# The product of gate and value in the channel mixers of a two-layer decoder, computed by GpSimd instead of VectorE

## The chip, the cores and the metric

The kernel runs on one core of one Trainium2 chip. The metric is the device time of one execution in microseconds (us). The engines of the core are TensorE (PE in the profile, its weight loads PEld), VectorE (DVE), ScalarE (ACT), GpSimd (POOL) and SyncE (SP), which here issues nearly all DMAs. Each engine runs its own queue in order; they meet only at semaphores.

## The reference, cut to what matters

Two layers, each a token mixer (block attention in the first, retention in the second) and a channel mixer, with a residual and a layer norm behind each. 256 tokens, 2048 features, everything in float32. The channel mixer is the part touched here; FFN_DIM is 5632:

```python
def conv_ffn(x, w_in, conv_w, conv_b, w_out):
    u = jnp.einsum('bsd,df->bsf', x, w_in)                 # 2048 -> 2 * 5632
    up = jnp.pad(u, ((0, 0), (CONV_WIDTH - 1, 0), (0, 0)))
    c = conv_b + up[:, 0:S] * conv_w[0]
    for j in range(1, CONV_WIDTH):                         # causal, width 3
        c = c + up[:, j:j + S] * conv_w[j]
    g, val = jnp.split(c, 2, axis=-1)
    return jnp.einsum('bsf,fd->bsd', jax.nn.gelu(g) * val, w_out)
```

## The kernel before, in words

**Products in parts.** Each float32 operand is split in a high part, rounded to the type fp32r that TensorE multiplies, and a low part, the rest. A product is the sum of three matmuls (high by high, high by low, low by high). So every chunk of weights takes three steps before it is used: SyncE loads it to `raw`; ScalarE rounds it to `w_hi` (helper `copy`, line 668); VectorE subtracts to `w_lo` (`split_chunk`, line 961).

**The ring.** A chunk is 256 rows by 512 columns of a weight (128 partitions x 1024 values). `raw`, `w_hi` and `w_lo` have four slots. When TensorE has finished chunk c (semaphore `products`), ScalarE rounds chunk c + 4 to the same slot, and VectorE makes its low part (`lo_ready`), for which TensorE waits ahead of chunk c + 4. The new load to `raw` is issued behind `lo_ready`. The helper `stream` on ScalarE and on VectorE writes out this sequence for the chunks of a product; other work is put into it by hand: `slots[s]` runs after the wait for chunk s and before that chunk's successor (s + 4) is rounded or split, `behind[s]` after it.

**The channel mixer** (`ffn` on each engine, twice in the program) goes over 11 steps of 512 gate features and 512 value features. A step has two products of 8 chunks, on TensorE in `wide_product`: for the gate into the PSUM banks `acc_ab`, for the value into `acc_cm`. A chunk of these is 8 pairs of a 512-column and a 256-column matmul (lines 435, 438). While TensorE is at the next step's gate product, the value just computed is worked on:
- ScalarE copies the sums out to `conv_u` (at the last chunk of the product before), and at slot 0 begins `conv_v` with the bias and the last tap (`value_start`, line 818).
- VectorE, at slot 1, adds the other taps, 8 instructions (`conv_taps`, line 1240, semaphore `conv_tap`), then multiplies `conv_v` by the gate `conv_g`, on which ScalarE has done the GELU one product earlier (line 1253, semaphore `gated`), and only then splits chunk 5.
- ScalarE, at slot 2, waits for `gated` and rounds `conv_v` to the hidden block `hid_hi` (`round_hidden`), then rounds chunk 6.
- VectorE, at slot 3, makes `hid_lo` (`low_hidden`, line 1259), then splits chunk 7.

Of the 11 steps the first and the last are written out, nine are a loop (`Fori`). The last step's value is worked on during the first chunks of the output product, which reads all of `hid_hi` and `hid_lo`.

**GpSimd** does nothing in the channel mixers. It has the square roots of the layer norms (`ln_rsqrt(n)`, an add and a pow of 128x1 for each token tile, lines 935 and 938) and of the retention's group norms (lines 949 and 951), in the order of the program.

Of the kernel before, what the change touches and what calls it, by code (L numbers as in the profile page):

```python
# [24 lines left out]
ALU = mybir.AluOpType  # L25
# [20 lines left out]
FSTEPS = F // COLS  # L46
# [85 lines left out]
def build_trunk(nc, x, x_by_feature, weights, attn_tab, causal, ident_in, ret_tab, decay_tab, conv_in, ln_g, ln_b, out):  # L132
    with ExitStack() as ctx:
# [3 lines left out]
        def sem(name):  # L137
            return ctx.enter_context(nc.semaphore(name))
# [36 lines left out]
        def views(start, *parts):  # L175

            size = word * (2 * FT * SEQ if start == arena_at else 2 * D)
            got, at = [], 0
            for name, shape, dt in parts:
                got.append(nc.alloc_sbuf_tensor_at(name, shape, dt, offset=start + at))  # L180
                at += word * int(np.prod(shape[1:]))
            assert at <= size, (name, at)
            return got

        ln_gain, ln_bias = views(side_at, ("ln_gain", [P, D], F32), ("ln_bias", [P, D], F32))
        conv_u, conv_g, conv_v = views(side_at, ("conv_u", [P, 4, SEQ], F32), ("conv_g", [P, 4, SEQ], F32),
                                       ("conv_v", [P, 4, SEQ], F32))
# [47 lines left out]
        def merged(*slots):  # L235
# [28 lines left out]
        conv_copied, conv_start, conv_tap, gelu_done, gated, hid_hi_done, hid_ready = (  # L264
            sem("conv_copied"), sem("conv_start"), sem("conv_tap"), sem("gelu_done"), sem("gated"), sem("hid_hi_done"),
            sem("hid_ready"))
# [25 lines left out]
        @block.sync  # L292
        def _(sp):
            def load(s, chunk):
                sp.dma_start(raw[:, s], weights[chunk]).then_inc(raw_in[s], 16)

            def load_x(q):
                sp.dma_start(x_t[:, X_LOADS[q]], x_by_feature[:, X_LOADS[q]]).then_inc(x_in[q], 16)

            def load_half(s, k, signal):  # L300
                sp.dma_start(raw[:, s, k], weights[s, :, k]).then_inc(signal, 16)

            load_half(0, 0, half0_in)
            load_half(0, 1, raw_in[0])
            load_x(2)
            load_half(1, 0, half1_in)
            load_half(1, 1, raw_in[1])
            for s in range(2, RING):
                load_x(1 + s)
                load(s, s)  # L310
            for q in range(1 + RING, len(X_LOADS)):
                load_x(q)
            with sp.Fori(0, TURNS - 1) as i:
                for s in range(RING):

                    sp.wait_ge(lo_ready, RING * i + (s + 1))
                    sp.dma_start(raw[:, s], weights[bass.ds(RING * i + (RING + s), 1)].rearrange(
                        "a p k n -> p (a k) n")).then_inc(raw_in[s], 16)
            for i in range(0, len(STORES), 2):
                store(sp, i)  # L320
# [609 lines left out]
        @block.gpsimd  # L930
        def _(pool):
            def ln_rsqrt(n):
                for t in range(TT):
                    pool.wait_ge(ln_mean, TT * n + t + 1)
                    pool.tensor_tensor(ln_ve[:, t:t + 1], ln_mv[:, t, 1:2], eps_tile[:, t:t + 1],
                                       ALU.add).then_inc(ln_eps, 1)
                    pool.wait_ge(ln_eps, TT * n + t + 1)
                    pool.tensor_tensor(ln_rstd[:, t:t + 1], ln_ve[:, t:t + 1], neg_half[:, t:t + 1],
                                       ALU.pow).then_inc(ln_scale, 1)

            pool.memset(idle_tile[:].bitcast(F32), 0.0).then_inc(idle_set, 1)
            pool.memset(neg_half[:], -0.5).then_inc(half_set, 1)
            pool.memset(eps_tile[:], EPS).then_inc(half_set, 1)
            pool.wait_ge(half_set, 2)
            for n in range(2):
                ln_rsqrt(n)
            with pool.Fori(0, RHEADS) as hd:
                pool.wait_ge(gn_mean, TT * hd + TT)
                pool.tensor_tensor(gn_ve[:], gn_mv[:, :, 1], eps_tile[:], ALU.add).then_inc(gn_eps, 1)
                pool.wait_ge(gn_eps, hd + 1)  # L950
                pool.tensor_tensor(gn_rstd[:], gn_ve[:], neg_half[:], ALU.pow).then_inc(gn_scale, 1)
            for n in range(2, 4):
                ln_rsqrt(n)


        @block.vector
        def _(dve):
# [273 lines left out]
            def conv_taps(layer, occ, feature, dst):  # L1231

                for column, shift in ((2, 1), (1, 2)):
                    for f in range(4):
                        par = conv_par[:, layer, bass.ds(feature + f, 1), column:column + 1]
                        if shift == 1:
                            dve.wait_ge(conv_start, 4 * occ + f + 1)
                        else:
                            dve.wait_ge(conv_tap, 8 * occ + f + 1)
                        dve.scalar_tensor_tensor(out=dst[:, f, shift:SEQ], in0=conv_u[:, f, 0:SEQ - shift],  # L1240
                                                 scalar=par.rearrange("p a b -> p (a b)"), in1=dst[:, f, shift:SEQ],
                                                 op0=ALU.mult, op1=ALU.add).then_inc(conv_tap, 1)

            def ffn(layer, q_in, n_in, nc_in, q_out, n_out, nb_out, last):
                def gate_taps(i):
                    conv_taps(layer, 2 * (FSTEPS * layer + i), 4 * i, conv_g)

                def value_taps(i):
                    n = FSTEPS * layer + i
                    conv_taps(layer, 2 * n + 1, FT + 4 * i, conv_v)  # L1250
                    dve.wait_ge(conv_tap, 16 * n + 16)
                    dve.wait_ge(gelu_done, n + 1)
                    dve.tensor_tensor(conv_v[:], conv_v[:], conv_g[:], ALU.mult).then_inc(gated, 1)

                def low_hidden(i):
                    n = FSTEPS * layer + i
                    dve.wait_ge(hid_hi_done, n + 1)
                    c = bass.ds(4 * i, 4)
                    dve.tensor_tensor(hid_lo[:, c, :], conv_v[:], hid_hi[:, c, :].bitcast(F32),
                                      ALU.subtract).then_inc(hid_ready, 1)  # L1260

                def gate_sum(i):
                    return {XCH - 1: [lambda: conv_sum(acc_ab, 2 * (FSTEPS * layer + i), a_free)]}

                def value_block(i):
                    return {1: [lambda: gate_taps(i)],
                            XCH - 1: [lambda: conv_sum(acc_cm, 2 * (FSTEPS * layer + i) + 1, c_free)]}

                def behind_value(i):
                    return {1: [lambda: value_taps(i)], 3: [lambda: low_hidden(i)]}  # L1270

                stream(q_in, RING, then=WIDE)
                stream(q_in + 1, XCH, {2: [lambda: gate_taps(0)], XCH - 1: [
                    lambda: conv_sum(acc_cm, 2 * FSTEPS * layer + 1, c_free)]}, place=WIDE, then=WIDE)
                stream(q_in + 1 + XQ, XCH, merged(behind_value(0), gate_sum(1)), place=WIDE, then=WIDE)
                with dve.Fori(0, FSTEPS - 2) as i:
                    turn = q_in + 1 + 2 * XQ + 2 * XQ * i
                    stream(turn, XCH, value_block(i + 1), place=WIDE, then=WIDE)
                    stream(turn + XQ, XCH, merged(behind_value(i + 1), gate_sum(i + 2)), place=WIDE,
                           then=WIDE)  # L1280
                stream(q_out - XQ, XCH, value_block(FSTEPS - 1), place=WIDE, then=TOKENS)


                stage = 2 * layer + 2
                stream(q_out, HCH, merged(behind_value(FSTEPS - 1), {
                    HCH - 1: [lambda: residual(stage, 0, acc_a, a_free, n_out)]}))
                stream(q_out, HCH, {HCH - 1: [lambda: residual(stage, 1, acc_b, b_free, nb_out)]}, at=HCH)
                stream(q_out + OQ, HCH, {HCH - 1: [lambda: residual(stage, 2, acc_a, a_free, n_out + 1)]})
                if last:
                    stream(q_out + OQ, HCH - 2 * RING, behind=early_slots(4, HCH), at=HCH, early_at=EARLY_FROM[4][1])  # L1290
                    last_layer_norm(stage)
                else:
                    stream(q_out + OQ, HCH - RING, behind=early_slots(2, HCH), at=HCH, early_at=EARLY_FROM[2][1])
                    layer_norm(stage, Q_RET)
# [181 lines left out]
```

## Time and profile before

| what | value |
|---|---|
| median of 3 runs | 2578.63 us (2578.56 to 2578.81) |
| span of the profiled execution | 2576.9 us |
| TensorE busy, matmul / weight load | 2562.3 us (99%) / 2235.9 us (87%) |
| VectorE busy | 1605.3 us (62%), 1814 instructions |
| ScalarE busy | 1201.0 us (47%) |
| GpSimd busy | 15.9 us (1%), 39 instructions |
| granted TensorE clock, mean | 0.999 of full |
| DMA | 496.01 MB, 192 GB/s over the span |
| w_lo, line 961 | 894 instructions of 1223 ns |
| gate times value, line 1253 | 22 instructions of 1226 ns |

The span lies 1.7 us below the median of the runs. Busy times are shares of the whole program; the matmuls follow one another with hardly a gap, and the two engines that prepare weights have idle time between chunks. A time line row gives start and duration in us from the span's start, then engine, line, operation and tiles, the number of instructions merged in it, and in brackets the idle time ahead of it with what ended it.

### The profile page before, as it was taken

To read this page: it belongs to the slowest core of one execution; us is meant where nothing else is said; L and a number is where in the kernel's file an instruction comes from. 1 tells how busy PE (TensorE), PEld (TensorE's weight loads), DVE (VectorE), ACT (ScalarE), POOL (GpSimd) and SP (SyncE) were. 2 spreads that over 40 slices of the span, in tenths; PEclk is the share of its full clock that TensorE was granted. 3 is DMA by queue.
4 is the path that set the end of the run, shared out by engine and by line. 5 is a ranking of instruction groups with operands and counts; after the bars stand their busy time and mean duration, and the time that the engine had idled before them with its cause. 6 is when DMAs were issued, how large, how long until landed. Compare 5 with 4: busy or idle time off the path is not lost.

```text
span 2576.9 us, 40503 instructions
## 1 busy us (share of the span) xinstructions
PE 2562.3 (99%) x14334; PEld 2235.9 (87%) x14334; DVE 1605.3 (62%) x1814; ACT 1201.0 (47%) x1349; POOL 15.9 (1%) x39
## 2 busy tenths in 40 slices
PE   9999999999999999999999999999999999999998
PEld 8999888888888888888888888888888888888887
DVE  6666667667666644565555565555766667675455
ACT  4444445555555533434444344443455555554332
POOL 0000000000000000000000000000000000000000
PEclk9999999999999999999999999999999999999999
DMA  8554574555555666655555555566555555556554
GB/s 278 177 174 165 183 243 151 197 186 199 188 195 195 221 207 193 216 180 180 180 180 178 187 179 179 180 221 195 171 196 186 198 187 196 187 198 237 193 189 154
DMA packets 142027, 496.01 MB, mean 192 GB/s; under 512 B 15616, under 2 KB 17920, under 8 KB 141952
## 3 DMA queue, kind: packets, MB, share of 16 engines
q1 hardware_dynamic: 133344, 481.22, 56.3%
q10 hardware_dynamic: 8608, 13.73, 1.6%
q8 instruction: 53, 0.87, 0.1%
q14 instruction: 22, 0.18, 0.0%
HBM read 492.80 MB, written 2.10 MB: 192 GB/s over the span
## 4 chain that ended last, share of the span: by engine, by line
PE 99%; DVE 0%; DMA 0%; SPq 0%; POOL 0%; issue 0%; ACT 0%; DVEq 0%; POOLq 0%; ACTq 0%
PE acc_cm L435 12%; PE acc_ab L331 12%; PE acc_ab L334 12%; PE acc_ab L333 12%; PE acc_ab L435 11%; PE acc_cm L438 6%; PE acc_ab L438 6%; PE acc_ab L345 4%; PE acc_ab L348 4%; PE acc_ab L347 4%; PE acc_cm L331 3%; PE acc_cm L333 3%; PE acc_cm L334 3%; PE acc_cm L489 0%; PE acc_cm L619 0%; DMA raw<-in_weights_dram 0%
## 5 line engine op out<-in xcount | busy, mean ns | idle before, releaser
L961 DVE TENSOR_TENSOR w_lo<-raw,w_hi 128x1024 fp32r<-128x1024 f32 x894 | 1083.3, 1223 | 782.2 <-ACT w_hi L668 779.1
L668 ACT ACTIVATE w_hi<-raw 128x1024 fp32r<-128x1024 f32 (+1 forms) x898 | 935.5, 1054 | 857.7 <-PE acc_ab L334 448.3
L435 PE MATMUL acc_cm<-x_parts,w_hi 128*128 128x512 f32 x1408 | 480.1, 389 | 0.0
L435 PE MATMUL acc_ab<-x_parts,w_hi 128*128 128x512 f32 x1280 | 436.2, 389 | 0.0
L438 PE MATMUL acc_cm<-x_parts,w_lo 128*128 128x256 f32 x1408 | 389.2, 276 | 0.0
L438 PE MATMUL acc_ab<-x_parts,w_lo 128*128 128x256 f32 x1280 | 353.8, 276 | 0.0
L435 PEld LDWEIGHTS acc_cm<-x_parts,w_hi 128*128 128x128 f32 x1408 | 264.3, 188 | 54.9
L345 PE MATMUL acc_ab<-x_parts,w_hi 128*128 128x256 f32 x1020 | 284.9, 279 | 2.5 <-DVE w_lo L961 1.5
L435 PEld LDWEIGHTS acc_ab<-x_parts,w_hi 128*128 128x128 f32 x1280 | 240.3, 188 | 50.0
L348 PE MATMUL acc_ab<-x_parts,w_lo 128*128 128x256 f32 x1020 | 282.3, 277 | 0.0
L347 PE MATMUL acc_ab<-x_parts,w_hi 128*128 128x256 f32 x1020 | 282.2, 277 | 0.0
L331 PE MATMUL acc_ab<-w_hi,hid_hi 128*128 128x512 f32 x684 | 266.4, 390 | 0.0
L333 PE MATMUL acc_ab<-w_lo,hid_hi 128*128 128x512 f32 x684 | 266.4, 389 | 0.0
L334 PE MATMUL acc_ab<-w_hi,hid_lo 128*128 128x512 f32 x684 | 266.3, 389 | 0.0
L438 PEld LDWEIGHTS acc_cm<-x_parts,w_lo 128*128 128x128 f32 x1408 | 264.5, 188 | 0.1
L438 PEld LDWEIGHTS acc_ab<-x_parts,w_lo 128*128 128x128 f32 x1280 | 240.4, 188 | 0.0
L345 PEld LDWEIGHTS acc_ab<-x_parts,w_hi 128*128 128x128 f32 x1020 | 191.6, 188 | 3.5 <-issue 1.7
L347 PEld LDWEIGHTS acc_ab<-x_parts,w_hi 128*128 128x128 f32 x1020 | 191.7, 188 | 0.4
L348 PEld LDWEIGHTS acc_ab<-x_parts,w_lo 128*128 128x128 f32 x1020 | 191.6, 188 | 0.0
L331 PE MATMUL acc_cm<-w_hi,x_parts 128*128 128x512 f32 x384 | 152.1, 396 | 0.0
L334 PEld LDWEIGHTS acc_ab<-w_hi,hid_lo 128*128 128x128 f32 x684 | 128.5, 188 | 26.8
L333 PEld LDWEIGHTS acc_ab<-w_lo,hid_hi 128*128 128x128 f32 x684 | 128.5, 188 | 26.5
(153 smaller groups left out, 2959.7 us busy)
## 6 DMA issues: line engine op xcount, KB each, us to landing
raw<-in_weights_dram SPq DMA_DIRECT2D x910, 512.0 KB, 4.1
ln_gain<-in_ln_g_dram ACTq DMA_DIRECT2D x16, 256.0 KB, 4.6
ln_bias<-in_ln_b_dram ACTq DMA_DIRECT2D x16, 256.0 KB, 5.9
h<-in_x_dram ACTq DMA_DIRECT2D x4, 512.0 KB, 7.3
x_t<-in_x_by_feature_dram SPq DMA_DIRECT2D x7, 256.0 KB, 8.3
raw<-in_weights_dram SPq DMA_DIRECT2D x4, 256.0 KB, 4.3
decay_sb<-in_decay_tab_dram ACTq DMA_DIRECT2D x1, 1024.0 KB, 8.5
out_dram<-h SPq DMA_DIRECT2D x4, 256.0 KB, 2.5
```

The lines of the kernel that those rows point to most:

```text
L331: pe.matmul(o, xh[:, kt + k, c], wh[:, k], start=first and k == 0, stop=False, skip_group_check=True)
L333: pe.matmul(o, xh[:, kt + k, c], wl[:, k], start=False, stop=False, skip_group_check=True)
L334: done = pe.matmul(o, xl[:, kt + k, c], wh[:, k], start=False, stop=True, skip_group_check=True)
L345: pe.matmul(o, wh[:, k, c], xh[:, kt, :], start=first and f % 2 == 0, stop=False, skip_group_check=True)
L347: pe.matmul(o, wh[:, k, c], xl[:, kt, :], start=False, stop=False, skip_group_check=True)
L348: last = pe.matmul(o, wl[:, k, c], xh[:, kt, :], start=False, stop=True, skip_group_check=True)
L435: pe.matmul(acc[:, f], wh[:, k, c], x_parts[:, CK * s + k].rearrange("p a n -> p (a n)"), start=s == 0 and k == 0, stop=False, skip_group_ ...
L438: last = pe.matmul(acc[:, f, SEQ:2 * SEQ], wl[:, k, c], x_hi[:, CK * s + k, :], start=False, stop=True, skip_group_check=True)
L668: return act.activation(o, i, ACT.Copy)
L961: dve.tensor_tensor(wl, raw[:, at % RING], wh.bitcast(F32), ALU.subtract).then_inc(lo_ready, 1)
```

## The change

The multiply leaves `value_taps` on VectorE, with its two waits. GpSimd gets it, in a function `gate_value` with the same two waits, in two loops of 11: one between the first and the second layer norm's roots, one between the third's and the fourth's.

```diff
-            for n in range(2):
-                ln_rsqrt(n)
+
+            def gate_value(n):
+                pool.wait_ge(conv_tap, 16 * n + 16)
+                pool.wait_ge(gelu_done, n + 1)
+                pool.tensor_tensor(conv_v[:], conv_v[:], conv_g[:], ALU.mult).then_inc(gated, 1)
+
+            ln_rsqrt(0)
+            with pool.Fori(0, FSTEPS) as i:
+                gate_value(i)
+            ln_rsqrt(1)
...
-            for n in range(2, 4):
-                ln_rsqrt(n)
+            ln_rsqrt(2)
+            with pool.Fori(0, FSTEPS) as i:
+                gate_value(FSTEPS + i)
+            ln_rsqrt(3)
...
                 def value_taps(i):
                     n = FSTEPS * layer + i
                     conv_taps(layer, 2 * n + 1, FT + 4 * i, conv_v)
-                    dve.wait_ge(conv_tap, 16 * n + 16)
-                    dve.wait_ge(gelu_done, n + 1)
-                    dve.tensor_tensor(conv_v[:], conv_v[:], conv_g[:], ALU.mult).then_inc(gated, 1)
```

The order of instructions on VectorE, in the first step of the first channel mixer, from chunk 4's low part to the low parts of the chunks after `hid_lo`. Before:

```order
L961 TENSOR_TENSOR w_lo<-raw,w_hi 128x1024 [waits hi_ready,products]
L1240 SCALAR_TENSOR_TENSOR conv_v<-conv_u,conv_par,conv_v 128x255 [waits conv_start,products]
L1240 SCALAR_TENSOR_TENSOR conv_v<-conv_u,conv_par,conv_v 128x255 [waits conv_start] x3
L1240 SCALAR_TENSOR_TENSOR conv_v<-conv_u,conv_par,conv_v 128x254 [waits conv_tap] x4
L1253 TENSOR_TENSOR conv_v<-conv_v,conv_g 128x1024 [waits gelu_done,conv_tap]
L961 TENSOR_TENSOR w_lo<-raw,w_hi 128x1024 [waits hi_ready]
L961 TENSOR_TENSOR w_lo<-raw,w_hi 128x1024 [waits hi_ready,products]
L1259 TENSOR_TENSOR hid_lo<-conv_v,hid_hi 128x1024 [waits hid_hi_done,products]
```

And now, with the lines of the changed file:

```order
L971 TENSOR_TENSOR w_lo<-raw,w_hi 128x1024 [waits hi_ready,products]
L1250 SCALAR_TENSOR_TENSOR conv_v<-conv_u,conv_par,conv_v 128x255 [waits conv_start,products]
L1250 SCALAR_TENSOR_TENSOR conv_v<-conv_u,conv_par,conv_v 128x255 [waits conv_start] x3
L1250 SCALAR_TENSOR_TENSOR conv_v<-conv_u,conv_par,conv_v 128x254 [waits conv_tap] x4
L971 TENSOR_TENSOR w_lo<-raw,w_hi 128x1024 [waits hi_ready]
L971 TENSOR_TENSOR w_lo<-raw,w_hi 128x1024 [waits hi_ready,products]
L1266 TENSOR_TENSOR hid_lo<-conv_v,hid_hi 128x1024 [waits hid_hi_done,products]
```

The low part of chunk 5 now stands directly behind the last tap; the rest keeps its order. On GpSimd, between the roots of the first layer norm and those of the second, stands:

```order
 L938 TENSOR_TENSOR ln_rstd<-ln_ve,neg_half 128x1 [waits ln_eps]
+L952 UNCONDITIONAL_BRANCH
+L952 ISA
+L948 REGISTER_ALU [waits conv_tap]
+L949 TENSOR_TENSOR conv_v<-conv_v,conv_g 128x1024 [waits gelu_done]
+L952 REGISTER_ALU
+L952 COMPARE_AND_BRANCH
 L935 TENSOR_TENSOR ln_ve<-ln_mv,eps_tile 128x1 [waits ln_mean]
```

One multiply in the body of a loop was added there, and the same again ahead of the fourth layer norm's roots. TensorE, ScalarE and SyncE have the same instructions in the same order as before.

## Rows read from the trace of the kernel before

**Rows 1.** Waits; then busy us and clock by window, 410 to 900.

```profile
PE acc_ab L345 <- DVE w_lo L961: 1.5, 1, 1.5
...
ACT hid_hi L668 <- DVE conv_v L1253: 108.5, 22, 4.9
...
410.00:900.00 490.00, 490.00 (x2839) 432.07 (x2838) 333.07 (x399) 270.38 (x313) 0.00 (x0) 1.00 0.59 196
```

**Rows 2.** Time line of VectorE, one step in the loop, 564 to 590.

```profile
570.81 1.23 DVE L961 TENSOR_TENSOR w_lo<-raw,w_hi 128x1024 fp32r<-128x1024 f32 x1 [2.65 <-ACT w_hi L668]
571.96 3.24 DVE L1240 SCALAR_TENSOR_TENSOR conv_v<-conv_u,conv_par,conv_v 128x255 f32<-128x255 f32 x8
575.32 1.23 DVE L1253 TENSOR_TENSOR conv_v<-conv_v,conv_g 128x1024 f32<-128x1024 f32 x1
576.46 1.22 DVE L961 TENSOR_TENSOR w_lo<-raw,w_hi 128x1024 fp32r<-128x1024 f32 x1
578.71 1.23 DVE L961 TENSOR_TENSOR w_lo<-raw,w_hi 128x1024 fp32r<-128x1024 f32 x1 [1.04 <-ACT w_hi L668]
...
580.99 3.48 DVE L961 TENSOR_TENSOR w_lo<-raw,w_hi 128x1024 fp32r<-128x1024 f32 x3
```

**Rows 3.** Time line of ScalarE, same stretch.

```profile
564.74 1.03 ACT L668 ACTIVATE conv_u<-acc_cm 128x1024 f32<-128x1024 f32 x1 [1.66 <-PE acc_cm L438]
...
569.74 2.00 ACT L668 ACTIVATE w_hi<-raw 128x1024 fp32r<-128x1024 f32 x2
576.67 1.06 ACT L668 ACTIVATE hid_hi<-conv_v 128x1024 f32 x1 [4.94 <-DVE conv_v L1253]
577.64 2.94 ACT L668 ACTIVATE w_hi<-raw 128x1024 fp32r<-128x1024 f32 x3
...
586.50 1.03 ACT L668 ACTIVATE conv_u<-acc_ab 128x1024 f32<-128x1024 f32 x1 [1.66 <-PE acc_ab L438]
```

**Rows 4.** Time lines of TensorE's matmuls and weight loads, beginning of that gate product.

```profile
564.54 0.39 PE L435 MATMUL acc_ab<-x_parts,w_hi 128*128 128x512 f32 x1
...
564.43 0.19 PEld L435 LDWEIGHTS acc_ab<-x_parts,w_hi 128*128 128x128 f32 x1
```

**Rows 5.** Time lines of ScalarE and VectorE, first step, written outside the loop.

```profile
434.18 1.03 ACT L668 ACTIVATE conv_u<-acc_cm 128x1024 f32<-128x1024 f32 x1 [1.66 <-PE acc_cm L438]
...
445.59 1.22 DVE L961 TENSOR_TENSOR w_lo<-raw,w_hi 128x1024 fp32r<-128x1024 f32 x1
447.88 1.22 DVE L961 TENSOR_TENSOR w_lo<-raw,w_hi 128x1024 fp32r<-128x1024 f32 x1 [1.07 <-ACT w_hi L668]
```

**Rows 6.** By tile, GpSimd: ns min/median/max, first and last start, forms.

```profile
L941 POOL MEMSET idle_tile<- x1: 418/418/418, 0.7 to 0.7; 128x384 f32 x1
...
L935 POOL TENSOR_TENSOR ln_ve<-ln_mv,eps_tile x8: 189/190/685, 381.5 to 2568.6; 128x1 f32<-128x1 f32 x8
...
L949 POOL TENSOR_TENSOR gn_ve<-gn_mv,eps_tile x8: 192/195/195, 1187.2 to 1674.6; 128x2 f32<-128x2 f32 x8
```

**Rows 7.** Time lines of GpSimd and VectorE at layer norms, by time within each.

```profile
381.55 0.69 POOL L935 TENSOR_TENSOR ln_ve<-ln_mv,eps_tile 128x1 f32<-128x1 f32 x1 [380.32 <-DVE ln_mv L1112]
...
388.31 0.55 POOL L938 TENSOR_TENSOR ln_rstd<-ln_ve,neg_half 128x1 f32<-128x1 f32 x1
1105.19 0.19 POOL L935 TENSOR_TENSOR ln_ve<-ln_mv,eps_tile 128x1 f32<-128x1 f32 x1 [716.33 <-DVE ln_mv L1112]
1105.46 0.87 POOL L938 TENSOR_TENSOR ln_rstd<-ln_ve,neg_half 128x1 f32<-128x1 f32 x1
...
381.43 1.42 DVE L1118 SCALAR_TENSOR_TENSOR h<-h,ln_mv,ln_gain 128x512 f32<-128x512 f32 x2
...
387.88 0.63 DVE L997 TENSOR_TENSOR x_parts<-acc_cm,x_parts 128x512 fp32r<-128x512 f32 x1
...
1105.15 1.44 DVE L1118 SCALAR_TENSOR_TENSOR h<-h,ln_mv,ln_gain 128x512 f32<-128x512 f32 x2
```

**Rows 8.** Time lines of VectorE and TensorE at the start; busy us and clock, 10 to 20.

```profile
19.00 0.69 DVE L990 TENSOR_TENSOR x_parts<-x_t,x_parts 128x512 fp32r<-128x512 f32 x1
...
19.74 0.38 PE L345 MATMUL acc_ab<-x_parts,w_hi 128*128 128x256 f32 x1 [0.90 <-DVE x_parts L990]
...
10.00:20.00 10.00, 7.56 (x65) 7.19 (x64) 5.88 (x7) 5.73 (x8) 0.00 (x0) 1.00 0.98 376
```

In the window rows the columns are: the stretch, its length, busy us (and instructions) of PE, PEld, DVE, ACT and POOL, the granted clock as a share of full, the DMA's busy share, GB/s. In the waits they are: who waited for whom, us in total, times, the longest.

## The prediction

> **What bounds the kernel now.** I read the page's busy shares first, then who waited for whom, then the time lines of one step of the channel mixer. TensorE is busy for 2562.3 of 2576.9 us. It spends only a few us waiting, the longest wait at the start; in the 490 us of the first channel mixer that the table of windows shows it is busy for 490.00 at a clock of 1.00 [rows 1]. So nothing can be won there by unloading VectorE. At best the change is worth nothing. What can be lost is the lead that the two halves of each weight chunk have over TensorE, and this lead has to be measured chunk by chunk.
>
> A product in the mixers is 8 chunks. TensorE begins the gate product of the next step at 564.54 [rows 4]; ScalarE, released by the ends of products, copies out at 564.74 and 586.50 [rows 3], so a product takes 21.76 us and a chunk 2.72. Counting from 564.54, chunk 5 begins at 578.14, chunk 6 at 580.86, chunk 7 at 583.58. The weight load comes 0.11 before the matmul [rows 4], and a waiting TensorE begins 0.05 after the VectorE instruction that releases it has ended (19.00 + 0.69, then 19.74) [rows 8]. A chunk's w_lo must therefore be done 0.16 before the chunk's beginning.
>
> In that stretch VectorE's queue holds [rows 2]: w_lo of chunk 4 (570.81), the 8 taps of the value (571.96 to 575.20), the product of gate and value (575.32 to 576.55), w_lo of chunk 5 (576.46 to 577.68), then a wait, w_lo of chunk 6 (578.71 to 579.94), hid_lo, w_lo of chunk 7 (from 580.99, three in a row). ScalarE stands from 571.74 to 576.67 waiting for the product, rounds the hidden block (hid_hi), and only behind that rounds w_hi of chunk 6 from 577.64 [rows 3]. That wait is 108.5 us over 22 steps [rows 1]. So the product is on the road to chunk 6: product, hid_hi, w_hi 6, w_lo 6. **The leads** now are 578.14 - 0.16 - 577.68 = 0.30 us at chunk 5, 580.86 - 0.16 - 579.94 = 0.76 at chunk 6, 583.42 - 582.2 = 1.2 at chunk 7. TensorE's 99% hides that it has under one microsecond to spare here. The first and last step of each mixer, written outside the loop, have more at chunk 6: the copy at 434.18 puts the product's beginning at 433.98, chunk 6 at 450.30, and its w_lo is done at 449.10 [rows 5], a lead of 1.04; I take 1.0 for all four.
>
> **The change, part by part.** Removed from VectorE: 22 instructions of 1.23 us, 27 us, none of it on TensorE's path: 0. Chunk 5's w_lo moves up to the last tap's end, about 575.12 to 576.34, and its lead grows from 0.30 to 1.64.
>
> Added on GpSimd: 22 multiplies of 128x1024, each behind a wait for the taps and the GELU. Queued behind them on GpSimd are only the small norm instructions, due hundreds of us later, and GpSimd issues no DMA here: 0. The price G of one isn't in the trace. Its nearest rows are a memset of 384 columns in 418 ns and adds with two inputs of 1 and 2 columns in 190 and 195 ns [rows 6]. With about 0.1 us fixed, the memset writes a column in 0.84 ns. A multiply that does all its reading beside the writing would cost 0.19 + 1023 x 0.84 ns = 1.05 us, the low bound. By the step of 5 ns a column between the adds it would be 0.19 + 5.1 = 5.3 us, the high bound; that step is between tiny instructions, and I trust it less. If the two inputs are read one behind the other, each at 0.84 ns a column, G is 1.9; if the write takes its turn too, 2.8. I take about the middle, **2.3 us**. The Trainium skill, GPSIMD Engine Reference, 3.1 (Elementwise: side-by-side cycle accounting), gives 4497 ns for a two-input add of 2048 columns; half of it, as an estimate, is 2.25. No row here has that size, and by it the total below would be about one microsecond less.
>
> **When it can start.** GpSimd begins about 0.1 after the last tap, at 575.30. By then VectorE is 0.18 into w_lo of chunk 5, which reads two tiles in SBUF. Do the two engines disturb each other? The norm's rows say so [rows 7]. At 381.55, 0.12 after VectorE began two `center` instructions (both inputs in SBUF, 0.71 us each), GpSimd's add took 0.69 instead of 0.19 and ended at 382.24, just after the first center's end at 382.14. At 1105.46 the pow took 0.87 and ended 0.46 after the first center (1105.87); at 388.31, begun while VectorE's instruction of 387.88 read PSUM as one input, it took 0.55. So GpSimd waits for the end of a VectorE instruction with two SBUF inputs that has begun before it. The Trainium skill says this in SBUF: State Buffer, Who interferes with whom: the port pair is held for a whole instruction, and the later one is fully blocked. By that rule the multiply waits until 576.34; without it the total would be that of the fourth rival below. The trace agrees with the rule.
>
> The multiply then ends at 576.34 + 2.3 - 0.09 (the blocked add ended 0.10 after it was let in, of 0.19, so a little of the fixed part had been spent) = 578.55. ScalarE starts hid_hi 0.12 later, as now (576.55 to 576.67): 578.67, **2.00 us later than now**. Chunk 6's w_lo shifts by the same, against a lead of 0.76: TensorE stands for 1.24 us in a step of the loop, and for 1.00 in the four others. Chunk 7's w_lo shifts by 2.00 against 1.2 of its own and the 1.24 that TensorE has already lost: no second stall. After it ScalarE and VectorE catch up, since their leads widen to several us before the gate product ends, so that each step begins afresh and each pays again.
>
> **The sum:** 18 x 1.24 + 4 x 1.00 = 22.3 + 4.0 = 26.3 us. In general it is 22 G - 24.3 us above G = 1.3. The profiled execution spans 2576.9, the median of the runs is 2578.63; I keep the difference of 1.7 and forecast 2578.6 + 26.3 = 2604.9. For G of 1.9 it is 17.5 (2596.1), for 2.8 it is 37.3 (2615.9).
>
> **Rivals.**
> 1. GpSimd is cheap and the time does not move. If reading hides behind writing, G is 1.05, the multiply ends at 577.30, the shift is 0.75 and stays within the lead of 0.76: 2578.6. It decides at G = 1.1. For it speaks only the memset's rate; against it that the multiply has two inputs and the memset none. Chance 0.05, a fifth of that for a gain beyond 0.2%.
> 2. GpSimd is dear: G from 2.8 to 5.3, by the step between the small adds. 2616 to 2578.6 + 92.3 = 2671. The chain product, hid_hi, w_hi 6 would then be nearly everything that TensorE waits for. Chance 0.12.
> 3. GpSimd gets in first. At 1105.19, 0.04 after VectorE's beginning, the add took its plain 0.19 [rows 7]: so close, order is open. Then VectorE's w_lo of chunk 5 waits: it ends at 575.30 + G + 1.23 against 577.98, a stall of G - 1.45 = 0.85 in the loop. Outside it chunk 5 has a lead of 447.42 - 446.81 = 0.61 [rows 5] instead of 0.30, so the stall there is about 0.55. The product is only G - 1.25 late, so chunk 6 adds none. 18 x 0.85 + 4 x 0.55 = 17.5: 2596. Chance 0.12.
> 4. The engines don't block each other at this size. The multiply starts at 575.30, the shift is G - 1.25 = 1.05, the stall 0.29 in the loop and 0.05 outside: 5.4 us, 2584. Against it stand the rows above. Chance 0.06.
> 5. The stalls bring TensorE's clock down. If one chunk after each stall ran at 1.2 instead of 2.4 GHz, 22 x 2.72 = 60 us would come on top: 2664. But between 10 and 20 us TensorE is busy for only 7.56 of 10 us, with a stand of 0.90 ahead of 19.74, at a granted 1.00 [rows 8]. Chance 0.03.
> That the change doesn't do what it says is excluded by the order of instructions: one multiply in each of two loops on GpSimd, none on VectorE.
>
> **How the numbers follow.** The forecast has 0.62. For 8 in 10 I reach down to rival 4 (2584), which takes in rival 3, and up to G = 3.1 in rival 2 (22 x 3.1 - 24.3 = 43.9, so 2622.5), which gives 0.62 + 0.12 + 0.06 and a little. A measurement of this kernel can tell about 0.2%, 5.2 us, from no change. Slower by more: the forecast, rivals 2, 3 and 5 and half of rival 4, 0.92. Within: half of rival 4 and most of rival 1, 0.07. Faster: 0.01.
>
> **What would show it.** In the profile after: GpSimd's multiply with a duration of about 2.3 plus up to 1.04 of standing, beginning about 0.1 after the last tap; 22 waits of ScalarE for it of about 6.9 us each (4.9 + 2.0); 22 waits of TensorE for w_lo of about 1.2 us, each at the seventh chunk of a gate product and none elsewhere; busy TensorE lower than 99%; layer norms, attention and retention as before. The prediction is wrong if TensorE waits at the sixth chunk (rival 3), if the multiply is about 1 or over 3 us, or if TensorE has waits in the gate's half of a step.

## The result: 1.27% slower

The changed kernel takes 2611.72 us (median of 4 runs, 2610.14 to 2612.14) against 2578.6 us of the kernel before in the same measurements: a ratio of 1.0127, 95% interval 1.0112 to 1.0141. That is 33.1 us more. The profiled execution spans 2608.4 us against 2576.9, 31.5 more.

### The profile page after: what moved, and what is told of

Read it like the earlier page. It is cut to its first block, busy times and chain, and to the rows that moved or that the text cites. A ratio compares the mean times of both kernels' runs of the same rounds, so it can differ in the third digit from the quotient of the medians.

```text
span 2608.4 us, 40553 instructions
## 1 busy us (share of the span) xinstructions
PE 2574.7 (99%) x14334; PEld 2240.0 (86%) x14334; DVE 1578.5 (61%) x1792; ACT 1198.5 (46%) x1349; POOL 87.1 (3%) x61
## 4 chain that ended last, share of the span: by engine, by line
PE 86%; DVE 4%; ACT 3%; issue 3%; POOL 2%; DMA 1%; DVEq 1%; ACTq 0%; SPq 0%; POOLq 0%
PE acc_cm L435 12%; PE acc_ab L331 12%; PE acc_ab L333 12%; PE acc_ab L334 12%; PE acc_cm L438 6%; PE acc_ab L435 4%; PE acc_ab L345 4%; PE acc_ab L347 4%; PE acc_ab L348 4%; PE acc_cm L331 3%; PE acc_cm L334 3%; PE acc_cm L333 3%; POOL conv_v L949 2%; PE acc_ab L438 2%; DVE conv_v L1250 2%
## 5 line engine op out<-in xcount | busy, mean ns | idle before, releaser
L435 PE MATMUL acc_ab<-x_parts,w_hi 128*128 128x512 f32 x1280 | 441.7, 392 | 18.7 <-DVE w_lo L971 18.7
L331 PEld LDWEIGHTS acc_ab<-w_hi,hid_hi 128*128 128x128 f32 x684 | 128.4, 188 | 29.5 <-issue 2.8
```

The source lines that it names most:

```text
L331: pe.matmul(o, xh[:, kt + k, c], wh[:, k], start=first and k == 0, stop=False, skip_group_check=True)
L435: pe.matmul(acc[:, f], wh[:, k, c], x_parts[:, CK * s + k].rearrange("p a n -> p (a n)"), start=s == 0 and k == 0, stop=False, skip_group_ ...
```

## The profile after

The head of the page says little. GpSimd has 71 us more, VectorE 27 less, TensorE is still at 99%:

```profile
span 2608.4 us, 40553 instructions
PE 2574.7 (99%) x14334; PEld 2240.0 (86%) x14334; DVE 1578.5 (61%) x1792; ACT 1198.5 (46%) x1349; POOL 87.1 (3%) x61
```

TensorE's busy time has itself grown, from 2562.3 to 2574.7, with the same instructions. Part of that is how matmuls are modelled at the end of a wait (the first one is given 0.50 us), part is real, as shown below.

The waits (who for whom, us in total, times, longest) name the loss. They answer to [rows 1]:

```profile
ACT hid_hi L668 <- POOL conv_v L949: 132.9, 19, 7.0
...
ACT hid_hi L668 <- PE acc_ab L438: 21.0, 3, 7.0
...
PE acc_ab L435 <- DVE w_lo L971: 18.7, 20, 1.0
PE acc_ab L331 <- DVE w_lo L971: 1.8, 2, 0.9
```

TensorE, which waited nowhere in the steps, now waits 22 times for a low part, once in each step (20 times in a gate product, twice in an output product). ScalarE's wait ahead of `hid_hi` went from 4.94 to 6.99 us; three of the 22 are put down to TensorE's instruction, with the same length. The multiply by tile (ns min/median/max, first and last start), and the time line of one loop step, which answers to [rows 2] and [rows 3]:

```profile
L949 POOL TENSOR_TENSOR conv_v<-conv_v,conv_g x22: 3220/3232/3237, 445.1 to 2368.4; 128x1024 f32<-128x1024 f32 x22
...
576.25 3.24 DVE L1250 SCALAR_TENSOR_TENSOR conv_v<-conv_u,conv_par,conv_v 128x255 f32<-128x255 f32 x8
579.40 1.22 DVE L971 TENSOR_TENSOR w_lo<-raw,w_hi 128x1024 fp32r<-128x1024 f32 x1
585.04 1.23 DVE L971 TENSOR_TENSOR w_lo<-raw,w_hi 128x1024 fp32r<-128x1024 f32 x1 [4.43 <-ACT w_hi L668]
...
583.00 1.06 ACT L668 ACTIVATE hid_hi<-conv_v 128x1024 f32 x1 [6.99 <-POOL conv_v L949]
583.97 3.89 ACT L668 ACTIVATE w_hi<-raw 128x1024 fp32r<-128x1024 f32 x4
...
579.64 3.23 POOL L949 TENSOR_TENSOR conv_v<-conv_v,conv_g 128x1024 f32<-128x1024 f32 x1 [41.60 <-DVE conv_v L1250]
...
586.32 0.50 PE L435 MATMUL acc_ab<-x_parts,w_hi 128*128 128x512 f32 x1 [1.01 <-DVE w_lo L971]
586.66 0.28 PE L438 MATMUL acc_ab<-x_parts,w_lo 128*128 128x256 f32 x1
586.78 0.40 PE L435 MATMUL acc_ab<-x_parts,w_hi 128*128 128x512 f32 x1
```

To be seen: the last tap ends at 579.49. VectorE goes straight on with chunk 5 (579.40 to 580.62). GpSimd starts at 579.64, inside that instruction, and ends at 582.87, which is 3.38 us after the last tap; VectorE's own multiply ended 1.35 after it (576.55 - 575.20). The product is 2.03 us late. Then hid_hi, w_hi 6 and w_lo 6 (ends 586.27), and TensorE goes on at 586.32.

What such a wait costs is read from the starts of the 512-column matmuls. They follow each other by 0.34 us; over a wait in the loop by 1.52, and once more by 0.46. So the stand is 1.18 us, the restart takes another 0.12, and together a wait costs **1.30 us**. It was 1.30 in 15 of the 18 loop steps, 0.90 in three, and 1.1 in the four steps written out.

The three short waits have a cause that the prediction did not know. After some waits TensorE comes back at another pace. Two windows of the same product, in the loop step before 586 and in the one behind it:

```profile
L435 PE MATMUL acc_cm<-x_parts,w_hi x45: 389/389/389, 549.8 to 564.7; 128*128 128x512 f32 x45
...
L435 PE MATMUL acc_cm<-x_parts,w_hi x44: 395/395/395, 594.8 to 609.9; 128*128 128x512 f32 x44
```

With 389 ns the pairs of a 512- and a 256-column matmul follow each other by 0.340 us, a chunk takes 2.72; with 395 ns by 0.350, a chunk 2.80. In the profiled execution this held from 586 to 631, 811 to 856 and 1926 to 1971, each time from one wait to the next: 3 x 127 pairs x 0.01 = 3.8 us. Longer chunks also give the product more time, which is why the wait at the end of such a stretch is 0.4 shorter. No granted clock goes with it: it is 1.00 in the windows from 600 to 620.

The sum for the profiled execution: 15 x 1.30 + 3 x 0.90 + 4 x 1.1 = 26.6 us of waits, 3.8 of slow pairs, and 0.55 by which everything was later already at the first layer norm (GpSimd's add at 382.10, before at 381.55), which the change does not touch: 31.0 of 31.5. (Over the eleven profiles of this document the first mixer's matmuls begin anywhere between 410.9 and 411.8.)

## The experiments

Theory A, from the prediction: only the way product, hid_hi, w_hi 6, w_lo 6 costs anything, with 2.2 to 2.4 us of GpSimd's own work and about 0.9 of standing behind VectorE. Its rivals were that the multiply takes 3.2 us whatever VectorE does, and that GpSimd costs something beyond being late. Theory C, on the pace, was formed on experiment 5. Times are medians; the kernel before gave 2578.6 to 2578.9 beside them.

**1. Chunk 5 is split ahead of the taps**, in the changed kernel, on VectorE:

```diff
-                    return {1: [lambda: value_taps(i)], 3: [lambda: low_hidden(i)]}
+                    return {2: [lambda: value_taps(i)], 3: [lambda: low_hidden(i)]}
```

> VectorE splits chunk 5 ahead of the value's taps, so nothing with two SBUF inputs runs on VectorE while GpSimd multiplies; the taps end 1.15 us later. Theory A (the multiply alone costs about 2.2 us, the other 1.0 of its 3.23 us is standing behind VectorE's instruction): its duration falls to 2.2 to 2.3 us, TensorE's wait per step grows by about 0.2, 2612 to 2618 us. Theory B (the multiply costs 3.2 us whatever VectorE does): 3.2 us, the product 1.15 us later still, 22 times 1.15 more: 2634 to 2640 us.

2619.82 us, ratio 1.0157 (1.0140 to 1.0174). The multiply, with nothing of VectorE's beside it:

```profile
L949 POOL TENSOR_TENSOR conv_v<-conv_v,conv_g x22: 2387/2394/2399, 446.0 to 2383.8; 128x1024 f32<-128x1024 f32 x22
```

2.394 instead of 3.232: it costs 2.4 us, and 0.84 was standing. The theory of a multiply of 3.2 us has fallen. The time is 2 us above what theory A allowed. The taps end 1.2 or 1.45 us later, not 1.15, so a wait in the loop costs 1.65 us, or 1.43 behind a slow stretch, where 1.5 was expected. And ten of the stretches between waits ran at the slow pace, against three in the changed kernel; the execution that was profiled is the longest of the four, 2624.61 us.

**2. ScalarE rounds the hidden block one slot later**, behind chunk 6's w_hi, in the changed kernel; VectorE's low part moves from slot 3 to 4:

```diff
-                    return {0: [lambda: value_start(i)], 2: [lambda: round_hidden(i)]}
+                    return {0: [lambda: value_start(i)], 3: [lambda: round_hidden(i)]}
...
-                    return {1: [lambda: value_taps(i)], 3: [lambda: low_hidden(i)]}
+                    return {1: [lambda: value_taps(i)], 4: [lambda: low_hidden(i)]}
```

> GpSimd multiplies as in the changed kernel, but ScalarE rounds the hidden block one slot later (behind chunk 6's w_hi, at slot 3), and VectorE makes its low part at slot 4. Theory A (all of the loss is the way product, hid_hi, w_hi 6, w_lo 6): TensorE waits nowhere in the steps, 2578 to 2582 us. Theory B (GpSimd's work costs TensorE or VectorE time by itself): at least a third of the 33 us stays, 2590 us or more.

2581.31 us, ratio 1.0010 (1.0001 to 1.0020). All but 2.5 of the 33 us are gone, though the multiply has become longer:

```profile
L949 POOL TENSOR_TENSOR conv_v<-conv_v,conv_g x22: 4350/4367/4372, 444.5 to 2339.5; 128x1024 f32<-128x1024 f32 x22
...
531.55 2.35 DVE L971 TENSOR_TENSOR w_lo<-raw,w_hi 128x1024 fp32r<-128x1024 f32 x2
...
531.79 4.37 POOL L949 TENSOR_TENSOR conv_v<-conv_v,conv_g 128x1024 f32<-128x1024 f32 x1 [39.15 <-DVE conv_v L1250]
```

The rows after the first are VectorE's and GpSimd's time lines. Chunk 6's w_hi is now ready early, so VectorE runs the splits of chunks 5 and 6 back to back, and GpSimd stands through both: 4.37 - 2.39 = 1.98 us. It was not let in between them. Nothing is hurt by it, since nothing that is due waits for the product any more. The 2.5 us left are two waits in the output products, where ScalarE's wait for all low parts, at slot 4, held back the chunk behind it:

```profile
PE acc_ab L331 <- DVE w_lo L971: 2.1, 2, 1.0
...
889.66 1.06 ACT L668 ACTIVATE w_hi<-raw 128x1024 fp32r<-128x1024 f32 x1 [3.43 <-DVE hid_lo L1266]
```

**3. That wait and the norm's loads at slot 6 as well**, on top of experiment 2:

```diff
-                stream(q_out, 2 * HCH, merged(behind_value(FSTEPS - 1), {4: [hidden_done]},
-                                              ln_slots(2 * layer + 2, 4)))
+                stream(q_out, 2 * HCH, merged(behind_value(FSTEPS - 1), {6: [hidden_done]},
+                                              ln_slots(2 * layer + 2, 6)))
```

> The second experiment (hidden block rounded one slot later, low part at slot 4), and in the last step of each mixer ScalarE's wait for all low parts and the loads of the norm's parameters stand at slot 6 instead of slot 4, where that wait held back chunk 8's w_hi for 3.43 us. Theory A: the two remaining waits of TensorE (1.04 us each) go, and the time is that of the kernel before, 2578.0 to 2579.5 us, not below it, though VectorE has 27 us less to do. Theory B (GpSimd's work gains something once it is off the path): below 2578.

2578.74 us beside 2578.85 of the kernel before, ratio 1.0000 (0.9991 to 1.0009). GpSimd's multiply is now harmless, and unloading VectorE by 27 us is worth nothing, as TensorE's 99% had said. None of the kernels tried beats the one before.

**4. As late, without GpSimd.** In the kernel before, VectorE multiplies behind chunk 5's split, and once more to a spare tile ahead of it:

```diff
+                def gate_value(i):
+                    n = FSTEPS * layer + i
                     dve.wait_ge(conv_tap, 16 * n + 16)
                     dve.wait_ge(gelu_done, n + 1)
+                    dve.tensor_tensor(conv_x[:], conv_v[:], conv_g[:], ALU.mult)
                     dve.tensor_tensor(conv_v[:], conv_v[:], conv_g[:], ALU.mult).then_inc(gated, 1)
...
-                    return {1: [lambda: value_taps(i)], 3: [lambda: low_hidden(i)]}
+                    return {1: [lambda: value_taps(i)], 2: [lambda: gate_value(i)], 3: [lambda: low_hidden(i)]}
```

> The kernel before, with VectorE multiplying behind chunk 5's split, and once more to a spare tile ahead of it: the product comes 2.0 to 2.1 us later than before, as late as with GpSimd, and GpSimd does nothing. Theory A (only the lateness counts): TensorE waits about 1.3 us at the seventh chunk of each gate product, 2607 to 2614 us. Theory B (a part of the loss needs GpSimd): below 2600 us.

2612.9 us, ratio 1.0131 (1.0114 to 1.0148), against 1.0127 of the changed kernel. The whole loss comes back with GpSimd idle. VectorE's product ends 3.41 us after the last tap, GpSimd's 3.38 to 3.40. That the two times are equal to within 1.2 us is in part chance: seven stretches ran at the slow pace here, three there, and the waits sum to 25.7 us instead of 26.6. The row of waits:

```profile
PE acc_ab L436 <- DVE w_lo L962: 17.7, 20, 1.0
```

Together with experiments 2 and 3 this settles the main question: it is the product's lateness and the waits that it causes, not which engine computes it.

**5. Half the multiply.** In the changed kernel GpSimd takes 512 of the 1024 columns; the other half of the gating is left out:

```diff
-                pool.tensor_tensor(conv_v[:], conv_v[:], conv_g[:], ALU.mult).then_inc(gated, 1)
+                pool.tensor_tensor(conv_v[:, 0:2], conv_v[:, 0:2], conv_g[:, 0:2], ALU.mult).then_inc(gated, 1)
```

> GpSimd multiplies only two of the four feature columns blocks (512 of 1024 columns); the other half of the gating is left out. Theory A: duration 3.23 less half of 2.2, so 2.1 to 2.3 us; the product is 0.9 to 1.0 late against a lead of 0.76, a wait of 0.2 in the loop's steps, none outside; 2581 to 2587 us. Theory B (a fixed cost makes up most of the 3.23 us): over 2.6 us and over 2592 us.

2590.88 us, ratio 1.0045 (1.0028 to 1.0061): 12 us where theory A allowed 8 at most. The duration was as expected, 2.124 us, and the waits were as small as expected, 0.19 us or less. There were ten of them, 1.9 us in all, which could not make 12 us. The pace could:

```profile
L949 POOL TENSOR_TENSOR conv_v<-conv_v,conv_g x22: 2110/2124/2131, 444.7 to 2352.2; 128x512 f32<-128x512 f32 x22
...
L435 PE MATMUL acc_cm<-x_parts,w_hi x339: 395/395/395, 2099.7 to 2330.0; 128*128 128x512 f32 x170
```

At 713 and at 2090 TensorE came back from a short wait at 0.350 us a pair. Its chunks were now longer, the product was in time, no wait followed, and it stayed at that pace to the end of the mixer: 463 + 719 pairs, 11.8 us. (The profiled execution took 2592.8 us, 14 more than the kernel before.) This gave theory C.

**6. A very small delay, without GpSimd.** The kernel before, with VectorE's multiply behind chunk 5's split (experiment 4 without the line for the spare tile).

> The kernel before, with VectorE's multiply behind chunk 5's split instead of ahead of it: the product is 0.95 us later, against a measured lead of 0.73. Theory A (only the waits cost): 0.2 us in each of the 18 loop steps, 2581 to 2584 us. Theory C (after a wait, however short, TensorE may come back at a slower pace of its matmul pairs, 0.350 instead of 0.340 us, and keeps it until the next wait): the waits plus up to 14 us in each mixer, 2585 to 2605 us, with stretches of 395 ns matmuls.

2595.47 us, ratio 1.0061 (1.0046 to 1.0076). Still 17 us are lost: theory A alone has fallen, theory C holds. The profiled execution has five waits of some 0.18 us each in the gate products and 1820 slow pairs, 18.2 us. In the profiled execution the slow pace began at 625 in the first mixer and at 1960 in the second, and lasted.

```profile
L435 PE MATMUL acc_cm<-x_parts,w_hi x503: 395/395/396, 1984.8 to 2339.7; 128*128 128x512 f32 x168
```

**7. One wait in each mixer.** As experiment 4, in the first of the 11 steps only:

```diff
+                    if isinstance(i, int) and i == 0:
+                        dve.tensor_tensor(conv_x[:], conv_v[:], conv_g[:], ALU.mult)
                     dve.tensor_tensor(conv_v[:], conv_v[:], conv_g[:], ALU.mult).then_inc(gated, 1)
...
-                    return {1: [lambda: value_taps(i)], 3: [lambda: low_hidden(i)]}
+                    steps = {1: [lambda: value_taps(i)], 3: [lambda: low_hidden(i)]}
+                    steps[2 if isinstance(i, int) and i == 0 else 1] = (
+                        [lambda: gate_value(i)] if isinstance(i, int) and i == 0
+                        else [lambda: value_taps(i), lambda: gate_value(i)])
+                    return steps
```

> The kernel before, with the product made late (multiply behind chunk 5's split and once more to a spare tile) only in the first step of each mixer; the other 20 steps are as before. Theory A (only the waits cost): two waits of about 1.1 us, every run at 2580.5 to 2581.5. Theory C (the pace is settled anew at each wait and kept): runs in clusters, at about 2581 where both mixers came back at 0.340, about 12 to 14 us more for each mixer that came back at 0.350, which then has 1350 slow pairs in a row.

The 12 runs fall in three clusters, as theory C said: six at 2580.5 to 2581.1, four at 2592.7 to 2593.7, two at 2605.6 to 2606.1. (The median, 2586.91, lies between two of them and means nothing.) The steps of 12.5 us are one and two mixers at the slow pace. The profiled execution has one of each, the same product in the first and in the second mixer:

```profile
L436 PE MATMUL acc_cm<-x_parts,w_hi x568: 395/395/395, 459.7 to 859.7; 128*128 128x512 f32 x190
...
L436 PE MATMUL acc_cm<-x_parts,w_hi x601: 389/389/389, 1929.8 to 2329.7; 128*128 128x512 f32 x151
```

1231 pairs at 0.350 after the wait at 450.8, 12.3 us; as many at 0.340 after the one at 1922.6. The two waits were 1.1 us each in both. So one wait of 1.1 us costs either 1.1 or 13.4 us, and executions of one kernel differ in it: by the clusters, 8 of the 24 mixers ran slow.

**8. GpSimd multiplies twice**, to a spare tile first, in the changed kernel:

```diff
+                pool.tensor_tensor(conv_x[:], conv_v[:], conv_g[:], ALU.mult)
                 pool.tensor_tensor(conv_v[:], conv_v[:], conv_g[:], ALU.mult).then_inc(gated, 1)
```

> The changed kernel, with GpSimd multiplying once more, to a spare tile, ahead of the product. Theory A (every us that the product is later than its lead is one us of TensorE in each of 22 steps; a multiply costs 2.2 to 2.4 us alone): waits of 3.2 to 3.4 us at the seventh chunk, 22 times 2.2 to 2.4 above the changed kernel: 2658 to 2666 us. Theory B (a wait that long is partly made up by the ring of four chunks, or brings TensorE's clock down): below 2650 or over 2680 us.

2701.72 us, ratio 1.0478 (1.0463 to 1.0493), 90 us above the changed kernel where theory A said 49 to 53. The waits grew as they should, from 1.30 to 3.64 us (distance of matmuls 3.86 - 0.34, and 0.12): 22 x 2.34 = 51 us. Nearly all the rest is the clock. Behind a wait TensorE's pairs follow each other by 0.64 instead of 0.34 us. The time line of its matmuls, and the window (us, busy us and instructions of PE, PEld, DVE, ACT, POOL, granted clock, DMA share, GB/s):

```profile
500.80 0.80 PE L436 MATMUL acc_ab<-x_parts,w_hi 128*128 128x512 f32 x1 [3.37 <-DVE w_lo L973]
501.39 0.41 PE L439 MATMUL acc_ab<-x_parts,w_lo 128*128 128x256 f32 x1
501.61 0.63 PE L436 MATMUL acc_ab<-x_parts,w_hi 128*128 128x512 f32 x1
...
506.68 0.39 PE L436 MATMUL acc_ab<-x_parts,w_hi 128*128 128x512 f32 x1
...
500.00:505.00 5.00, 4.20 (x13) 3.62 (x14) 5.00 (x5) 2.33 (x3) 0.00 (x0) 0.50 0.44 141
```

The granted clock is 0.50 there, the lower of its two levels, 1.2 GHz. Behind 18 of the 20 waits in gate products it stayed there for four to nine pairs, some 36 us in all; the two waits in the output products lowered it too. Theory B holds for waits of this length: the clock comes down.

**9. Half the multiply, and chunk 5 split first**: experiments 1 and 5 together, again with half of the gating left out.

> As the first experiment (chunk 5 split ahead of the taps), with GpSimd multiplying only 512 of 1024 columns; the other half of the gating is left out. With nothing of VectorE in the way the multiply should take half of 2394 ns and a little: 1.28 us if the slope is 2.17 ns a column with 0.17 us fixed. The product is then 1.25 us late against a lead of 0.73: waits of about 0.5 us, 2590 to 2604 us with the slow pace in some steps.

2593.44 us (2 runs), ratio 1.0057 (1.0040 to 1.0074), as expected.

```profile
L949 POOL TENSOR_TENSOR conv_v<-conv_v,conv_g x22: 1284/1287/1290, 446.1 to 2355.9; 128x512 f32<-128x512 f32 x22
```

1.287 us for 512 columns and 2.394 for 1024: 2.16 ns a column and 0.18 us fixed. And the standing behind chunk 5's split is the same at both widths, 2.124 - 1.287 = 0.84 and 3.232 - 2.394 = 0.84: a fixed time, set by the rest of VectorE's instruction (0.98 us from GpSimd's start to its end, at 580.62 in the time line above), not a slowdown in proportion.

## Why the prediction was right, point by point

- **The bound and the leads.** Right. A page with TensorE at 99% hid a lead of 0.76 us. Measured, it is the lateness less all that a wait costs, 2.03 - 1.30 = 0.73. Experiments 2 and 3 remove the waits by taking the product off the way to chunk 6.
- **The price G of the multiply.** 2.3 us by about the middle between two and three turns of the memset's 0.84 ns a column; 2.39 measured. At 2.16 ns a column it is just over two and a half turns. The Trainium skill's figure (GPSIMD Engine Reference, 3.1) led to an estimate of 2.25. That is 0.14 below what the run shows.
- **The start.** Put at 0.10 after the last tap, measured 0.15; the standing put at 1.04 less 0.09, measured 0.84. Lateness 2.00 by the prediction, 2.03 measured: with G 0.09 too low and the standing 0.11 too high, two errors cancelled.
- **The standing.** Right: it was read from the layer norms [rows 7], and experiments 1 and 9 show it. The rule of the Trainium skill (SBUF: State Buffer, Who interferes with whom), that the one which comes second is blocked until the first has ended, agrees with the 0.84 at both widths.
- **Where TensorE waits.** Right: once in each step, at the seventh chunk of the product behind, 22 times. (Two of these products are output products; the sum had them, the list of signs named gate products alone.) Rival 3, GpSimd getting in first, did not occur: it would have put the wait at the sixth.
- **The sum.** 26.3 us forecast, 33.1 measured, 31.5 in the profiled execution. Two terms were short. A wait cost 1.30 in the loop, not 1.24, and 1.1 outside, not 1.00: 1.5 us over all if all were of full length. The stand in it was 1.18, below the forecast; the 0.12 of the restart had no term. And the prediction had no term for the pace after a wait. In the profiled execution that is 3.8 us less 3 x 0.4 for the shorter waits, 2.6. The 0.55 at the start are no part of the change. The other runs took up to 2 us longer than the profiled one; two more slow stretches would do that, but only the profiled execution can be looked into.
- **Rival 5, the clock.** Right to be dismissed here: windows in the steps of the changed kernel show 1.00. Experiment 8 shows that it is a matter of the wait's length: with waits of 3.4 us instead of 1.0 in the waits' table the clock did come down.
- **What was luck.** The forecast is near the result because the waits were long enough to recur in every step, so that the pace was settled anew each time and came out slow behind 3 of the 20 waits in gate products. In experiment 4, with waits of the same length, it was 7. Had GpSimd been quicker, the same method would have failed: experiment 5 was forecast at 3 to 8 us and took 12, experiment 6 at 2 to 5 by theory A and took 17.

## What to carry to other kernels

When an engine shows 99%, measure what its suppliers are ahead by, chunk by chunk, before you move anything in their queues: here the margin was 0.76 us of 2578, and a product 2 us later cost up to 1.3 us in each of 22 steps, whichever engine computed it. If an operation moves to a slower engine, move its consumers back in their queues as well; with `round_hidden` one slot later, and the waits of the last step two slots later, the same multiply cost nothing, even at 4.4 us. And an engine that isn't the bound gave nothing when it was relieved.

## What the runs showed of the hardware that I had not expected

- **A wait of TensorE can leave it at a slower pace.** In the products that alternate 512- and 256-column matmuls, pairs followed each other by 0.340 us or by 0.350 at a granted clock of 1.00. The pace changed only at a wait, of 0.05 to 1.5 us (in experiment 8, of 3.5), and was kept until the next one or to the end of the mixer: up to 12.5 us in a mixer from one wait. In the output product behind it, with only 512-column matmuls, the durations were 389 ns again. Two regularities stand in the seven profiles with such waits at a granted clock of 1.00 (the changed kernel, experiments 1, 4 to 7 and 9), 97 waits in gate products. Of 23 waits that came behind a slow stretch, not one was followed by another slow one. Of the 74 others, 30 were followed by the slow pace, and in all 30 the second distance behind the wait (the 0.46 above) was 0.454 to 0.456 us, in none of the other 44. So it isn't plain chance; the cause stays open.
- **GpSimd stands through two VectorE instructions in a row** that each read two SBUF tiles: 1.98 us of 4.37 in experiment 2. It isn't so for every GpSimd instruction: in [rows 7] the add of 381.55 and the pow of 1105.46 end at 382.24 and 1106.33, before the second of VectorE's two instructions does (382.85 and 1106.59). Those are of one column; no run varies the size under two instructions in a row.
- **The clock's price.** Waits of 1.0 to 1.4 us left the granted clock at 1.00; behind most waits of 3.4 us it was 0.50 for four to nine pairs, and a pair took 0.64 instead of 0.34.
